# Expert outputs kept in memory rows and fetched per token, and a gated embedding that starts from x itself

## The edit

For seven of the eight pairs, ScalarE now sends `y` by DMA to rows of an internal DRAM tensor. After the last gather, GpSimd fetches for each token its two rows by indirect DMA, four fetches of 128 rows, and VectorE multiplies them by the token's weights and adds them to `x`. Only the last pair is still scattered by matmul. The loops over pairs are unrolled. The down matmuls finish one half of the columns before the other. The gated embedding transposes `x` instead of the normed `x`, puts the factor of the norm into the scale of the tanh, and splits its projection into four groups that stand between the other matmuls.

```diff
+STORED = PAIRS - 1
...
+    y_rows = nc.dram_tensor("y_rows", (2 * STORED * CAP, D), F32, kind="Internal").ap()
...
-            with sp.Fori(0, PAIRS - 1) as j:
+            for j in range(PAIRS - 1):
...
             pe.wait_ge(s["picked"], cum(l, "picked", 1))
-            gather()
+            gather(0, KT // 2)
+            gather(KT // 2, KT)
...
-                pe.wait_ge(s["added"], cum(l, "added", 4 * j + 1))
-                if not last:
+                if last:
+                    turn_pick()
+                    turn_activation(j)
+                else:
                     pe.wait_ge(s["picked"], cum(l, "picked", j + 2))
-                    gather()
-                    pe.wait_ge(s["act_ready"], cum(l, "act_ready", j + 1))
-                    turn_activation()
-
-                pe.wait_ge(s["y_act"], cum(l, "y_act", j + 1))
-                pe.wait_ge(s["y_dve"], cum(l, "y_dve", j + 1))
-                for n in range(4):
...
-                    scatter(n)
-                pe.wait_ge(s["pickw_ready"], cum(l, "pickw_ready", j + 1))
-                for t in range(TT):
-                    m = nc.tensor.transpose(ps[:, 0, t * P:(t + 1) * P], pickw[:, t, :], ident)
-                m.then_inc(s["pick_turned"], 1)
+                    gather(0, KT // 2)
+                    turn_activation(j)
+                    gather(KT // 2, KT)
...
-                for f in range(FT):
-                    for half in range(2):
+                for half in range(2):
+                    for f in range(FT):
...
-            pe.wait_ge(s["added"], cum(l, "added", 4 * PAIRS + 5))
-            for half in range(2):
...
+            embed(0)
+            turn_x(0)
+            embed(1)
+            turn_x(1)
+            embed(2)
             turned_in(2)
...
+            ple_gate(0)
+            ple_gate(1)
+            embed(3)
+            arrived(P_PG - EARLY + 1)
+            ple_gate(2)
+            ple_gate(3)
...
+                act.wait_ge(s["down_half"], cum(l, "down_half", j + 1))
+                if j:
+                    act.wait_ge(s["y_stored"], cum(l, "y_stored", 16 * j))
                 A(y[:, 0:512], ps[:, 5, :], ACT.Copy).then_inc(s["y_act"], 1)
+                if j < STORED:
+                    act.wait_ge(s["y_act"], cum(l, "y_act", j + 1))
+                    act.wait_ge(s["y_dve"], cum(l, "y_dve", j + 1))
+                    act.dma_start(y_rows[j * P:(j + 1) * P, :], y).then_inc(s["y_stored"], 16)
...
-                A(pth[:, n % 2, :], ps[:, n, :], ACT.Tanh, scale=0.5).then_inc(s["ple_th"], 1)
+                A(pth[:, n % 2, :], ps[:, n, :], ACT.Tanh, scale=rstd[:, n % 2:n % 2 + 1]).then_inc(s["ple_th"], 1)
...
+            pool.wait_ge(s["dest_ready"], cum(l, "dest_ready", 1))
+            pool.wait_ge(s["gathered"], cum(l, "gathered", 2 * PAIRS))
+            pool.wait_ge(s["y_stored"], cum(l, "y_stored", 16 * STORED))
+            for n in range(2 * TT):
+                t, r = n // 2, n % 2
+                if t:
+                    pool.wait_ge(s["yg_added"], cum(l, "yg_added", r + 1))
+                at = r * TT + t
+                nc.gpsimd.indirect_dma_start(
+                    xn[:, r, :], None, y_rows, bass.IndirectOffsetOnAxis(ap=dest_i[:, at:at + 1], axis=0),
+                    bounds_check=2 * STORED * CAP - 1, oob_is_err=False).then_inc(s[f"yg_in{r}"], 16)
...
+            def add_stored(n):
+
+                t, r = n // 2, n % 2
+                dve.wait_ge(s[f"yg_in{r}"], cum(l, f"yg_in{r}", 16 * (t + 1)))
+                if r:
+                    dve.wait_ge(s["yg_added"], cum(l, "yg_added", n))
+                V.scalar_tensor_tensor(out=x[:, t, :], in0=xn[:, r, :], scalar=dest_w[:, r, t:t + 1],
+                                       in1=x[:, t, :], op0=ALU.mult, op1=ALU.add).then_inc(s["yg_added"], 1)
...
-                add_scattered(4 * j + 1)
+                if j == 0:
+                    dve.wait_ge(s["weighted"], cum(l, "weighted", 1))
+                    make_dest()
+                if j == STORED - 1:
+                    make_pickw(PAIRS - 1)
+                if last:
+                    for n in range(2 * TT):
+                        add_stored(n)
                 used(dve, l, ATT_PIECES + E_DOWN + 1, j)
+                if j:
+                    dve.wait_ge(s["y_stored"], cum(l, "y_stored", 16 * j))
                 V.tensor_copy(y[:, 512:1024], ps[:, 6, :]).then_inc(s["y_dve"], 1)
```

More of the change, by code:

```diff
@@ L32 @@
 PAIRS = NE // 2
+STORED = PAIRS - 1
+NO_ROW = 8192
 EPS = 1e-6
@@ L81 @@
 C_TRI = C_POW + TT
-CN = C_TRI + 16
+C_ROW = C_TRI + 16
+CN = C_ROW + NE
 def slopes():
@@ L124, in tables @@
     c[:, C_TRI:C_TRI + 16] = np.tril(np.ones((4, 4)), -1).ravel()
+    c[:, C_ROW:C_ROW + NE] = np.where(np.arange(NE) < 2 * STORED, np.arange(NE) * CAP - 1, NO_ROW)
     return c.astype(np.float32)
@@ L143 @@
 PER_LAYER = dict(
-    ple_in=16, last_gate_in=32, sq_act=3, sq_dve=3, ms_ready=3, rstd_ready=3, xn_dve=3, xn_act=3,
+    ple_in=16, last_gate_in=32, sq_act=3, sq_dve=3, ms_ready=3, rstd_ready=3, xn_dve=2, xn_act=2,
     turned=3 * KT // 2, hT_act=3 * KT // 2, hT_dve=3 * KT // 2, kcv_out=1, qb_out=1, kb_out=1, qa_out=1, ka_out=1,
@@ L150 @@
     hidT_ready=1, x_added=4, logitsT=1, logitsT_ready=1, routed=1, rank_in=1, ranked=1, counted=1, gexp_in=1, gexp=1,
-    eexp_in=1, eexp=1, route_done=1, picked=PAIRS, pickw_ready=PAIRS, gathered=2 * PAIRS, xg_ready=2 * PAIRS,
-    th_ready=PAIRS, act_ready=PAIRS, act_turned=PAIRS, actT_ready=PAIRS, pick_turned=PAIRS, pickT_ready=PAIRS + 1,
-    y_act=PAIRS + 1, y_dve=PAIRS + 1, scattered=4 * PAIRS + 4, added=4 * PAIRS + 5, ple_q=4, ple_z=2, ple_th=4,
+    eexp_in=1, eexp=1, route_done=1, picked=PAIRS, pickw_ready=1, gathered=2 * PAIRS, xg_ready=2 * PAIRS,
+    th_ready=PAIRS, act_ready=PAIRS, act_turned=PAIRS, actT_ready=PAIRS, pick_turned=1, pickT_ready=1,
+    down_half=PAIRS, y_act=PAIRS, y_dve=PAIRS, scattered=4, added=4, weighted=1, dest_ready=1, y_stored=16 * STORED,
+    yg_in0=32, yg_in1=32, yg_added=4, ple_q=4, ple_z=2, ple_th=4,
     ple_x=4)
@@ L248, in build_trunk @@
         over_w = take(TT * NE).rearrange("p (t n) -> p t n", t=TT)
+        srow = take(TT * NE)
+        svalid = take(TT * NE)
+        placed = take(2 * TT * NE).rearrange("p (r t n) -> p r t n", r=2, t=TT)
+        placed_x = take(2 * TT * NE).rearrange("p (r n) -> p r n", r=2)
+        dest = take(2 * TT).rearrange("p (r t) -> p r t", r=2)
+        dest_w = take(2 * TT).rearrange("p (r t) -> p r t", r=2)
         pick = take(TT * P).rearrange("p (t n) -> p t n", t=TT)
@@ L270, in build_trunk @@
         most_i = sb("most_i", [P, 1], I32)
+        dest_i = sb("dest_i", [P, 2 * TT], I32)
+        rows = tab[:, C_ROW:C_ROW + NE]
         ident = tab[:, C_ID:C_ID + P]
@@ L299, in build_trunk @@
             xg_ready th_ready act_ready act_turned actT_ready pick_turned pickT_ready y_act y_dve
-            scattered added
+            scattered added down_half weighted dest_ready y_stored yg_in0 yg_in1 yg_added
             ple_q ple_z ple_th ple_x padded""".split()
@@ L364, in head_v @@
             return vb[:, 0 if kind == "s" else 1, t, (h // REP) * HD:(h // REP + 1) * HD]
+        PLE_BANKS = (5, 6, 7, 4)
         def used(eng, l, i, j=0):
@@ L645, in pe_layer, with gather @@
             m.then_inc(s["counted"], 1)
-            def gather():
-                for k in range(KT):
+            def gather(k0, k1):
+                for k in range(k0, k1):
                     for t in range(TT):
@@ L652, in gather @@
                                pick[:, t, :], start=(t == 0), stop=(t == 1))
-                    if k % 4 == 3:
-                        m.then_inc(s["gathered"], 1)
+                m.then_inc(s["gathered"], 1)
             SCATTER_BANKS = (7, 2, 3, 4)
@@ L664, in pe_layer, with turn_activation @@
             pe.wait_ge(s["picked"], cum(l, "picked", 1))
-            gather()
-            def turn_activation():
+            gather(0, KT // 2)
+            gather(KT // 2, KT)
+            def turn_activation(j):
+                pe.wait_ge(s["act_ready"], cum(l, "act_ready", j + 1))
                 for f in range(FT):
@@ L670, in turn_activation, with turn_pick, pair @@
                 m.then_inc(s["act_turned"], 1)
-            def pair(j, last=False):
+            def turn_pick():
+                pe.wait_ge(s["pickw_ready"], cum(l, "pickw_ready", 1))
+                for t in range(TT):
+                    m = nc.tensor.transpose(ps[:, 2, t * P:(t + 1) * P], pickw[:, t, :], ident)
+                m.then_inc(s["pick_turned"], 1)
+            def pair(j):
+                last = j == PAIRS - 1
                 def got(k):
@@ L682, in pair @@
                 pe.wait_ge(s["xg_ready"], cum(l, "xg_ready", 2 * j + 2))
-                pe.wait_ge(s["pickT_ready"], cum(l, "pickT_ready", j + 1))
                 for b, piece in ((0, E_GATE), (1, E_UP)):
@@ L691, in pair @@
                                 m.then_inc(piece_used, 1)
```

(152 more changed lines are left out.)

## What the kernel has to compute

```python
def hierarchical_moe(h, w_rg, b_rg, w_re, b_re, w_gate, w_up, w_down):
    ...
    ew = jax.nn.softmax(tv, axis=-1) * gw
    local = jnp.sum(jax.nn.one_hot(ti, EXPERTS_PER_GROUP, dtype=jnp.float32) * ew[..., None], axis=1)
    y = jnp.zeros_like(tok)
    for g in range(N_GROUPS):
        gate_g = jnp.where((gsel == g)[:, None], local, 0.0).astype(tok.dtype)
        sl = slice(g * EXPERTS_PER_GROUP, (g + 1) * EXPERTS_PER_GROUP)
        a = jax.nn.silu(jnp.einsum('td,edh->teh', tok, w_gate[sl])) * jnp.einsum('td,edh->teh', tok, w_up[sl])
        y = y + jnp.einsum('teh,ehd->td', a * gate_g[..., None], w_down[sl])
    return y.reshape(B, S, D)

for i in range(DEPTH):
    ...
    x = x + hierarchical_moe(h, ...)
    gate = jax.nn.sigmoid(rms_norm(x, ple_norm[i]) @ w_ple_gate[i])
    x = x + gate * (p[i] @ w_ple_proj[i])
```

## Where the time went without the edit

| What | Value |
|---|---|
| Median of three runs | 939.23 us |
| Profiled execution, its own time | 939.59 us |
| Span of that execution's trace | 937.8 us |
| TensorE matmul busy | 871.4 us (93%) |
| VectorE busy | 284.2 us (30%) |
| ScalarE busy | 147.0 us (16%) |
| GpSimd busy | 17.9 us (2%) |
| DMA, mean over the span | 274 GB/s, 256.87 MB |

### Profiler output for the unedited kernel

One profiled execution on the slowest core, in us unless ns is written; L12 is line 12 of the kernel. 1 busy time (PEld: TensorE's weight loads), 2 busy tenths in 40 slices (PEclk: granted clock), 3 DMA queues, 4 the chain that ended last, 5 costly groups with the idle time before them and its releaser, 6 DMA issues.

```text
span 937.8 us, 10895 instructions
## 1 busy us (share of the span) xinstructions
PE 871.4 (93%) x4192; PEld 481.1 (51%) x4192; DVE 284.2 (30%) x862; ACT 147.0 (16%) x397; POOL 17.9 (2%) x27
## 2 busy tenths in 40 slices
PE   3999999699999999998979999996999999999895
PEld 3887674354444434433368856645443444434342
DVE  2311580323323123213230118605212332222223
ACT  2010480100000000001111007601000000000111
POOL 2000000000000000000020000000000000000000
PEclk9999999789999999999979999997999999999998
DMA  9784207329999999995214922162699999999301
GB/s 384 305 358 180 91 1 285 119 101 393 430 429 428 428 429 427 430 425 222 61 78 180 356 93 91 40 275 90 255 392 428 430 428 430 428 426 428 137 0 45
DMA packets 18882, 256.87 MB, mean 274 GB/s; under 512 B 2080, under 2 KB 2080, under 8 KB 3232
## 3 DMA queue, kind: packets, MB, share of 16 engines
q1 hardware_dynamic: 17984, 245.93, 63.4%
q10 hardware_dynamic: 864, 10.49, 2.8%
HBM read 255.36 MB, written 1.05 MB: 273 GB/s over the span
## 4 chain that ended last, share of the span: by engine, by line
PE 84%; issue 5%; DVE 5%; DMA 3%; ACT 2%; POOL 0%; DVEq 0%; SPq 0%; POOLq 0%; ACTq 0%
PE ps L688 23%; PE ps L450 13%; PE ps L443 12%; PE ps L721 11%; PE ps L651 7%; PE ps L661 6%; DMA ring<-w_expert_up_dram 2%; PE ps L552 2%; PE ps L561 1%; PE ps L551 1%; PE ps L586 1%; PE ps L427 1%; ACT hT L790 1%; PE ps L484 1%; PE ps L759 1%
## 5 line engine op out<-in xcount | busy, mean ns | idle before, releaser
L688 PE MATMUL ps<-ring,work 128*64 128x512 f32 x960 | 209.2, 592 | 2.5 <-DVE work L1212 2.1
L450 PE MATMUL ps<-ring,hT 128*128 128x512 f32 (+2 forms) x448 | 154.9, 505 | 4.1 <-ACT hT L790 2.7
L688 PEld LDWEIGHTS ps<-ring,work 128*64 128x64 f32 x960 | 71.4, 137 | 136.6 <-issue 136.5
L450 PEld LDWEIGHTS ps<-ring,hT 128*128 128x128 f32 x448 | 76.3, 190 | 79.1 <-issue 73.7
L443 PE MATMUL ps<-hT,ring 128*128 128x256 f32 x512 | 113.7, 384 | 2.0 <-ACT hT L790 2.0
L721 PE MATMUL ps<-ring,work 128*64 128x512 f32 x512 | 113.4, 595 | 0.0
L443 PEld LDWEIGHTS ps<-hT,ring 128*128 128x128 f32 x512 | 98.1, 193 | 17.0 <-ACT hT L790 2.8
L651 PEld LDWEIGHTS ps<-work,xn 128*128 128x128 f32 x512 | 63.8, 206 | 12.1 <-issue 11.4
L721 PEld LDWEIGHTS ps<-ring,work 128*64 128x64 f32 x512 | 35.4, 137 | 66.6 <-issue 66.6
L661 PE MATMUL ps<-work 128*128 128x512 f32 x144 | 65.7, 596 | 3.4 <-DVE work L1259 2.0
L651 PE MATMUL ps<-work,xn 128*128 128x128 f32 x512 | 66.8, 293 | 0.6 <-DVE work L1196 0.6
(11 more groups left out here) (159 smaller groups left out, 577.8 us busy)
## 6 DMA issues: line engine op xcount, KB each, us to landing
ring<-w_expert_up_dram SPq DMA_DIRECT2D x32, 2048.0 KB, 15.9
ring<-w_expert_down_dram SPq DMA_DIRECT2D x32, 2048.0 KB, 11.8
ring<-w_expert_gate_dram SPq DMA_DIRECT2D x28, 2048.0 KB, 13.4
ring<-w_in_dram SPq DMA_DIRECT2D x10, 2048.0 KB, 10.5
ring<-w_out_dram SPq DMA_DIRECT2D x4, 2048.0 KB, 8.6
work<-w_expert_gate_dram ACTq DMA_DIRECT2D x4, 2048.0 KB, 9.9
ring<-w_ple_gate_dram SPq DMA_DIRECT2D x4, 2048.0 KB, 15.4
ring<-w_cmp_k_dram SPq DMA_DIRECT2D x2, 2048.0 KB, 14.8
```

The source lines that it names most:

```text
L450: m = mm(ps[:, bank, c:c + n], hT[:, k, t * P:(t + 1) * P], w[:, k, col:col + n], start=(k == 0), stop=(k == KT - 1))
L688: m = mm(ps[a * CAP:(a + 1) * CAP, b, :], xg[:, k, a * CAP:(a + 1) * CAP], w2[a][:, k, :], start=(k == 0), stop=(k == KT - 1))
```

## Measured

Slower: a run takes 3.5% more time than it did.

The kernel after takes 972.04 us (median of 4 runs, 971.37 to 972.48) against 939.29 us for the kernel before on the same chip: a ratio of 1.0351, 95% interval 1.0324 to 1.0378. It is slower by some 33 us. The profiled execution's span is 970.7 us against 937.8.

A forecast was written before the change was run, and what follows sets the result against it. The prediction took TensorE and the DMA engines as level in the pair loop; last-pair and embedding gains, less pair 6's later end, made 2 to 4 us a layer, less some fetch delay: 935.0 us, range 928 to 945.

The forecast's parts named there:

- TensorE and the DMA engines are level in the pair loop: Pair loop, middle pair: TensorE and the DMA engines are both busy for all 28.70 us, at 427 GB/s.
- the 27 us a layer taken off TensorE: Seven pairs: 3.44 us of scatter and about 0.4 us of transposes each leave TensorE, nearly all returning as waiting for weights.
- pair 6 would end 1 to 3 us later: End of pair 6: stores add about 7.3 us ahead of its up weights, against some 2 us from earlier slot releases.
- The stores: Pair loop: each stored pair adds 0.52 MB, 1.2 us at 427 GB/s.
- the last pair would win about 4.4 us: Last pair: scatter truly removed, about 3.5 us; last scatter starts on the first half of y, 0.9 us sooner.
- the embedding would win 1.5 to 2 us a layer: Embedding: filling the rest of the 11 us between last add and gate matmuls, 7.11 of them projection, wins 1.5 to 2 us.
- the 2 to 4 of the forecast: Whole layer: the stated sum of the gains, 2 to 4 us a layer, before some delay of the fetches.
- Less some delay of the fetches: Fetches of stored outputs: their delay reduces the gain of 2 to 4 us a layer; no size given.
- the rival: Pair 6's store and four fetches take about 6 us each; layer 0 loses some 8 us, total near 944; slower: 0.32.

## Review

### Why the prediction was wrong

The prediction was 935 us in a range up to 945, with faster as the likeliest; the kernel takes 972. The main cause is that the indirect fetches of the stored outputs are late: they share the DMA engines with a saturated weight stream, and the end of each layer's experts waits for them. TensorE waits 20.7 us in layer 0 and 8.0 us in layer 1 ahead of the last two scatters. With the fetches and their adds left out the kernel took 934.3 us; with the whole computation, and the later weight transfers held back until the fetches had landed, it took 948.7 us and the two waits together fell from 28.7 to 4.2 us.

Point by point:

- That TensorE and the DMA engines are level in the pair loop, so that the 27 us a layer taken off TensorE (by the chain before nearer 26: 3.44 us of scatter and 0.22 of transposes, seven times) would nearly all come back as waiting for weights: right. A middle pair went from 28.7 to 30.6 us, with the DMA engines full. With neither stores nor fetches it took 29.4 us, and the whole loop over pairs 0 to 6 was then only 3 to 5 us shorter than before (196.0 and 198.3 us against 200.7 and 201.1).
- That pair 6 would end 1 to 3 us later: right in kind, too small. Counted from the layer's first gate matmul, it ended 4.7 and 4.4 us later. The stores were sized rightly (1.2 us each; with the fetches left out in both, the kernel without stores took 15.4 us less than with them). What was left out is that TensorE also lost clock in its waits for weights: after each wait of some 4 us in this kernel the up matmuls of a pair took 8.8 us where they take 7.0 at full clock (in pair 6 of layer 0 the granted clock was 0.65 in the first 3.2 us of them). In the middle pairs the weights hide that: without stores and fetches, a pair whose up matmuls took 8.8 us and the next, where they took 7.1, both lasted 29.4 us. In pair 6 the 1.8 us are paid.
- That the last pair would win about 4.4 us (the scatter gone, the last scatter started on the first half of y): 4.0 us up to the first scatter, in both layers, and what came behind was lost in the wait.
- That the embedding would win 1.5 to 2 us a layer: more. That part alone on the kernel before took 933.4 us against 940.1 for the kernel before measured beside it, 3.3 us a layer, of which the trace has 2.7 and 2.0 us in the embedding's own stretch. In layer 1 of the whole change this was eaten by the low clock after the wait: the first embedding matmuls took 3.78 us instead of 1.88, at a granted clock of 0.50 (the 1.2 GHz level).
- These terms, 4.4 us and 1.5 to 2 less 1 to 3, add up to 2.9 to 5.4 us a layer, not to the 2 to 4 of the forecast. The 934.3 us without fetches lie close to the 935 forecast partly by luck: pair 6 lost more than was said and the embedding won more.
- "Less some delay of the fetches" is the step that failed. The delay had no size; 935 leaves at most some 4 us for it in both layers together (939.2 less 8 is 931.2). The case in which each fetch takes 6 us was put down as the rival, with 8 us lost in layer 0. It was the rule, and even the rival was too mild. It had the spacing of the fetches right, 6.2 us, but a store and four fetches at 6 us each are 30 us, and store, round, add, round came to 44 where 23 us lay between the end of pair 6 and the first of the last scatters. The store took 11.4 us until it had landed, 3.5 of them ahead of its first packet. The first round took 17.5 us from its issue to its last landing, 4.4 of them ahead of its first packet. The second, whose fetches are issued as the first are added (there are two buffers for four fetches), took another 13.1. The copy of `y` for the last scatters stands behind the four adds on VectorE; what another order would save no run shows.
- In layer 1 no weights of a next layer follow. There the last fetch, with no weights moving beside it, landed 5.2 us after its issue, against 11.0 in layer 0, and TensorE's wait was 8.0 us instead of 20.7.

Why a fetch takes 6.2 us beside the stream: 0.52 MB in 6.2 us is 85 GB/s, a fifth of the 427 GB/s that flowed in that window. The stream moves rows of 16 KB per partition, the fetch rows of 4 KB, and turns of one row each give 4 parts in 20. In four us with fetches under way the weights moved 89 packets and 1.33 MB, the fetches 89 packets and 0.36 MB. With every weight piece cut into transfers of 4 KB rows it was 112 packets and 0.42 MB to 113 and 0.40 in two us, and the two fetches of a round landed 2.6 us apart. With the weights held back the fetches moved 0.64 MB in two us, so these are shares and not a fetch's own pace. So the share follows the length of the rows. The run with the cut pieces still took 967.1 us, as its weight stream slowed to 410 GB/s and the loop over pairs 0 to 6, 8.4 us longer in each layer, took back most of the 17.7 us by which the two waits fell. The Trainium skill, page "DMA: Bandwidth & Descriptors", section "Queues, rings and completion order", says that a DMA engine goes round the queues that have work and changes over only at the end of a packet; the equal packet counts, 89 to 89 and 112 to 113, agree with that. Why the first packet of a fetch comes later beside a full stream stays open.

### What to carry to other kernels

Where one engine and the DMA engines are level, as here, work moved from the engine into DMA is paid twice: the bytes lengthen the loop, and what comes back by DMA at the end shares the engines with whatever is being prefetched. Cost a small transfer beside a full stream at its share by row length, not at its size over the full rate, add the time ahead of its first packet (some 4 us here), and count the dependent trips (here a store and two rounds of fetches, 44 us) against the time that is really free. A change of several parts may hide a good one: the embedding alone was worth 6.7 us.

### What the runs showed of the hardware that was not expected

The share of a DMA queue could be shifted by cutting the other queue's transfers: spacing of two 0.52 MB fetches 6.2 us beside 16 KB rows, 2.6 us beside 4 KB rows, 2.1 to 2.5 us with the weight transfers held back. The same cut lowered the full stream from about 428 to 410 GB/s. The first packet of a fetch moved 4.2 to 4.5 us after its issue beside a full stream, with rows of either length, and 1.7 to 1.9 us after it where no weights were moving. In the kernel after, stores and fetches of 0.52 MB took 4.5 to 16.0 us from issue to landing, median 10.6. And a single long wait left TensorE at a low clock for the next matmuls: the two scatters ahead of the 20.7 us wait took 1.99 us at a granted clock of 1.00, the two behind it 3.70 us at 0.53.
